# Order of the routed experts in the block list: falling rank, or three-slot and two-slot ranks in turn

## The chip, the cores and the metric

The kernel is one program on one core of a Trainium2 chip. The metric is the device time of one execution in microseconds. Three runs of the kernel before gave 2487.63, 2490.47 and 2491.78 us; the median is 2490.47 us.

## What is computed

Two layers of a decoder run over 1056 tokens (1024 of a prompt, 32 of a sample group). Each layer has a token mixer, a cross attention and a mixture of experts. Only the mixture of experts is touched here. Each token goes to two of 32 experts, so there are 2112 (token, expert) pairs in a layer:

```python
def hier_moe(h, w_rg, b_rg, w_re, b_re, w_eg, w_eu, w_ed):
    x2 = h.reshape(n, D)                                   # n tokens, D = 1024
    g_sel = jnp.argmax(x2 @ w_rg + b_rg, axis=-1)          # one group of 4
    e_logit = (x2 @ w_re + b_re) of that group             # 8 experts
    top_p, top_i = lax.top_k(jax.nn.softmax(e_logit), 2)   # two of them
    # every expert e on its own tokens xb (D_EXPERT = 256):
    hid = jax.nn.silu(xb @ w_eg[e]) * (xb @ w_eu[e])
    y_slot = hid @ w_ed[e]
    y = sum over the two experts of y_slot * gate
```

## The kernel before

**Blocks and ranks.** The pairs are sorted into blocks of 128 rows (P = 128). A block has four groups of 32 rows (GRP), and one group belongs to one expert. Each expert has a rank (`place`, lines 2575 to 2578): experts 0 to 4 are held at ranks 0 to 4 (NW = 5), and the other 27 follow by falling number of tokens. `GROUPS` (line 51) says how many groups each rank owns, whatever the data: 3 each for ranks 0 to 4, 4 for rank 5, 3 each for ranks 6 to 22, 2 each for ranks 23 to 31. These are 88 groups, so NB = 22 blocks. What does not fit goes to overflow blocks, which a layer runs only if there are any (`n_over`); the trace shows 22 blocks in either layer.

**Which blocks a rank spans.** `experts_of(n)` is the slice of `GROUPS` of block n, and `last_block(r)` the last block with rank r. In the order before, block 17 holds ranks 22 and 23, block 18 ranks 24 and 25, block 19 ranks 26 and 27, block 20 ranks 28 and 29, block 21 ranks 30 and 31.

**TensorE** (lines 1465 to 1522) runs, for block n: `gate_up(n)` (line 1484, which waits for the gate and up weights of every expert of the block, `wg_full`), `turn_h(n - 1)` (line 1494), `turn_x(n + 1)` (line 1470), `down(n - 1)` (line 1508, which waits for the down weights). VectorE (line 2654) and ScalarE (lines 1896, 1901, 1907) take the results out of PSUM beside it.

**Weights** come in on SyncE's queue. There are five buffers for gate and up weights (2048 KB each) and five for down weights (1024 KB each); rank r uses buffer r % 5. Ranks 0 to 4 are loaded ahead of the stage. The loop at lines 697 to 705 does the other 27. It is in order: for each r from 5 it waits until `gate_up` of the last block of rank r - 5 is done and loads gate and up of r (`load_gu`, line 669), then waits until `down` of the last block of rank r - 6 is done and loads down of r - 1 (`load_dn`, line 672). After the loop (lines 706 to 727, first layer) SyncE waits for the blocks of ranks 28, 29 and 27 and issues the first loads of the next layer (lines 709, 710, 516).

**Rows** are gathered for a block and scattered after it by GpSimd's indirect DMAs (lines 2874 and 2880), on a second queue.

**Slot bases.** VectorE computes for each expert the first slot of its groups, `base`, from `place` (lines 2579 to 2585), on 128x32 tiles, in the routing that precedes the stage. `step(...)` makes the next instruction wait for this one; `step.mark(...)` doesn't.

Of the kernel before, what the change touches and what calls it, by code (L numbers as in the profile page):

```python
# [20 lines left out]
ALU = mybir.AluOpType  # L21
# [26 lines left out]
NG, EPG, NE, DE = 4, 8, 32, 256  # L48
GRP = 32
NW = 5  # L50
GROUPS = [r for r, n in enumerate([3] * NW + [4] + [3] * 17 + [2] * 9) for _ in range(n)]
NB = len(GROUPS) // (P // GRP)
OVER = 24
NBLK = NB + OVER
# [124 lines left out]
def build(nc, ins, outs):  # L179

    with ExitStack() as ctx:
        def sb(name, shape, dt=F32):
            return ctx.enter_context(nc.sbuf_tensor(name, shape, dt))
# [22 lines left out]
        order_i = sb("order_i", [P, NE], I32)  # L206
# [7 lines left out]
        def view(at, *shape):  # L214
            n = int(np.prod(shape))
            v = arena[:, at:at + n]
            names = [f"a{k}" for k in range(len(shape))]
            if len(shape) == 1:
                return v
            return v.rearrange(f"p ({' '.join(names)}) -> p {' '.join(names)}",  # L220
                               **{n_: s for n_, s in zip(names[1:], shape[1:])})
# [112 lines left out]
        nov, oend, base, jump = (view(R + 2504 + 32 * k, NE) for k in range(4))  # L334
        steps8, over_f = view(R + 2632, NE, 8), view(R + 324, OVER, NE)
        beats = view(VG + 4 * D, NE, NE)
        key, place, cap, order_f, excess = (view(VG + 5 * D + NE * k, NE) for k in range(5))
# [104 lines left out]
        def experts_of(n):  # L442

            return GROUPS[n * P // GRP:(n + 1) * P // GRP]

        def last_block(e):

            return max(n for n in range(NB) if e in experts_of(n))
# [62 lines left out]
        def _(sp):  # L511
# [20 lines left out]
            for l in range(DEPTH):  # L532
# [135 lines left out]
                def load_gu(j, e):  # L668
                    sp.dma_start(w_gu[j], ins["w_gu"][bass.ds(l, 1), bass.ds(e, 1)].rearrange("a b p k n -> p (a b k) n")).then_inc(wg_full[j][0], 16)

                def load_dn(j, e):
                    sp.dma_start(w_dn[j], ins["w_dn"][bass.ds(l, 1), bass.ds(e, 1)].rearrange("a b p k n -> p (a b k) n")).then_inc(wd_full[j][0], 16)
# [23 lines left out]
                held = None  # L696
                for r in range(NW, NE + 1):
                    if r < NE:
                        e = sp.value_load(order_i[0:1, r:r + 1], min_val=0, max_val=NE - 1)
                        sp.wait_ge(gu_done, last_block(r - NW) + 1)  # L700
                        load_gu(r % NW, e)
                    if r > NW:
                        sp.wait_ge(dn_done, last_block(r - 1 - NW) + 1)
                        load_dn((r - 1) % NW, held)
                    held = e
# [1278 lines left out]
        def _(dve):  # L1984
            step = Steps(dve, dve_step)
# [35 lines left out]
            for l in range(DEPTH):  # L2021
# [20 lines left out]
                u = pr[:, 0:2, :]  # L2042
# [23 lines left out]
                step.sync()  # L2066
                inv = con("pool_inv")
                fresh = [ds_[rows, k, :, POOL_BUF:E] for rows, k, _, ds_ in groups]
                for (rows, k, s_, _), f in zip(groups, fresh):
                    step.mark(dve.tensor_scalar(s_[rows, k, 0:SEQ], s_[rows, k, 0:SEQ], inv[rows, k:k + 1], None, ALU.mult))  # L2070
                    step.mark(dve.tensor_scalar(f, f, inv[rows, k:k + 1], None, ALU.mult))
                step.sync()
                for (rows, k, s_, _), f in zip(groups, fresh):
                    step.mark(dve.tensor_tensor(a[rows, k, 0:SEQ], s_[rows, k, 0:SEQ], u[rows, k, 0:SEQ], ALU.subtract))
                    last = dve.tensor_tensor(a[rows, k, SEQ:TOK].rearrange("p (b t) -> p b t", b=DB), f,
                                              dbuf[rows, k, :, POOL_BUF:E], ALU.subtract)
# [14 lines left out]
                for k in range(2):  # L2091
                    step.mark(dve.scalar_tensor_tensor(out=pr[:, 2 + k, :], in0=pr[:, 2 + k, :], scalar=gain("g_qn", k),
                                                       in1=rstd[:, 0, :], op0=ALU.mult, op1=ALU.mult))
                dve.scalar_tensor_tensor(out=pr[:, 4, :], in0=pr[:, 4, :], scalar=gain("g_kvn"), in1=rstd[:, 1, :],
                                         op0=ALU.mult, op1=ALU.mult).then_inc(lat_norm, 1)
# [195 lines left out]
                for lv, z in enumerate((2, 1)):  # L2291
                    e = d_e[:, lv, :].rearrange("p (n z) -> p n z", z=2 * z)
# [34 lines left out]
                for b in range(DB):  # L2327
                    if b == 5:
# [3 lines left out]
                                             in1=ps[:, STATE_BANKS[b % len(STATE_BANKS)], 0:GW], op0=ALU.mult,  # L2332
                                             op1=ALU.add).then_inc(st_ready, 1)
# [90 lines left out]
                if l == 0:  # L2424
                    dve.wait_ge(mstd_ready, 1)
                    step(dve.reciprocal(mem_r, mem_r))
                    for k in range(KT):
                        last = dve.scalar_tensor_tensor(out=mem_n[:, k, :], in0=mem[:, k, :], scalar=gain("g_mem", k), in1=mem_r,
                                                        op0=ALU.mult, op1=ALU.mult)
# [148 lines left out]
                step(dve.tensor_reduce(place, beats, AX, ALU.add))  # L2578
                step.mark(dve.tensor_scalar(cap, place, float(NW), float(GRP), ALU.is_equal, ALU.mult))
                step.mark(dve.tensor_scalar(jump, place, float(NW + 18), float(GRP), ALU.is_ge, ALU.mult))  # L2580
                step.mark(dve.tensor_scalar(base, place, float(NW), float(GRP), ALU.is_gt, ALU.mult))
                step(dve.tensor_scalar(nov, place, -float(NW + 18), 0.0, ALU.add, ALU.max))
                step.mark(dve.scalar_tensor_tensor(out=cap, in0=cap, scalar=float(3 * GRP), in1=jump, op0=ALU.add, op1=ALU.subtract))
                step(dve.scalar_tensor_tensor(out=base, in0=place, scalar=float(3 * GRP), in1=base, op0=ALU.mult, op1=ALU.add))
                step.mark(dve.scalar_tensor_tensor(out=base, in0=nov, scalar=-float(GRP), in1=base, op0=ALU.mult, op1=ALU.add))
                step(dve.tensor_tensor(excess, counts, cap, ALU.subtract))
                step(dve.tensor_tensor(steps8, excess.unsqueeze(2).broadcast_to([P, NE, 8]),
                                       con("steps").unsqueeze(1).broadcast_to([P, NE, 8]), ALU.is_gt))
# [128 lines left out]
                for t in range(NT + 2):  # L2717
                    if t in BY_DVE:
# [3 lines left out]
                                                 in1=comb[0:m, t % 3, :], op0=ALU.mult, op1=ALU.add).then_inc(c_ready, 1)  # L2722
                    if t >= 1:
                        u = t - 1
# [321 lines left out]
```

## Time and profile before

| what | us |
|---|---|
| median of three runs | 2490.47 |
| the profiled execution, its own time | 2477.46 |
| its span in the trace | 2475.7 |
| TensorE matmul, busy | 2301.5 (93%) |
| TensorE weight load, busy | 1359.3 (55%) |
| VectorE, busy | 1168.0 (47%) |
| ScalarE, busy | 657.2 (27%) |
| GpSimd, busy | 480.7 (19%) |

The granted TensorE clock is 0.979 of full over the span. The DMA engines are busy at a tenth to three tenths of their time in most of the span, and at nine tenths or more in two stretches, which are the two expert stages (about 942 to 1215 us and 2160 to 2433 us). In those the page shows 406 to 423 GB/s. A row of the timeline has the start in us, the duration in us, engine, line, operation, tiles and count. A row of the chain has the start, the duration and what the end of the span was waiting for there; "issue" is time for which the trace shows no releaser on another engine.

### The profile page before, as it was taken

How to read it: one execution, taken by the hardware profiler on the slowest of the kernel's cores; microseconds unless marked ns; L12 is line 12 of the kernel's file. 1: busy time of each engine (PE TensorE's matmuls, PEld its weight loads, DVE VectorE, ACT ScalarE, POOL GpSimd, SP SyncE). 2: the span in 40 equal slices, each digit the busy share in tenths (PEclk: the TensorE clock that was granted, in tenths of full speed). 3: DMA queues.
4: the chain of work that ended last, by engine and by line, in shares of the span. 5: the costliest groups of instructions: out<-in, count | busy, mean ns of one | idle time of the engine just before them, and what ended most of it. 6: DMA issues, size and time to landing. Idle time of an engine off the chain costs nothing.

```text
span 2475.7 us, 41476 instructions
## 1 busy us (share of the span) xinstructions
PE 2301.5 (93%) x17596; PEld 1359.3 (55%) x17596; DVE 1168.0 (47%) x2072; ACT 657.2 (27%) x1404; POOL 480.7 (19%) x590
## 2 busy tenths in 40 slices
PE   8999998889999999999899999988799999999984
PEld 5644565656666664333366456666566675733332
DVE  2455556874232354333263655568742342633334
ACT  1023554422012230111130335544220032211113
POOL 6003423520100001111260034235100000011113
PEclk9999999989999999999999999999899999999997
DMA  5001001163142148999840010011621411799996
GB/s 196 11 20 28 15 12 44 44 247 133 36 164 86 68 163 328 406 422 423 335 142 11 20 30 12 12 44 47 257 88 44 154 69 68 270 358 410 423 415 258
DMA packets 80288, 390.82 MB, mean 158 GB/s; under 512 B 20942, under 2 KB 25164, under 8 KB 60588
## 3 DMA queue, kind: packets, MB, share of 16 engines
q1 hardware_dynamic: 61948, 309.38, 32.5%
q0 software_dynamic: 17568, 76.57, 8.1%
q8 instruction: 143, 2.34, 0.4%
q10 hardware_dynamic: 576, 2.10, 0.2%
q14 instruction: 53, 0.43, 0.1%
HBM read 355.31 MB, written 41.41 MB: 160 GB/s over the span
## 4 chain that ended last, share of the span: by engine, by line
PE 76%; DVE 9%; issue 5%; ACT 3%; PEld 2%; DMA 2%; POOL 1%; POOLq 1%; PEldq 1%; SPq 0%; ACTq 0%; DVEq 0%
PE ps L1484 13%; PE ps L801 9%; PE ps L824 8%; PE ps L1508 6%; PE ps L1392 5%; PE ps L972 5%; PE ps L892 5%; PE ps L1192 3%; PE ps L984 2%; PE ps L950 2%; PE ps L1000 2%; PEld ps L824 2%; DVE arena L2225 2%; PE ps L1470 2%; PE ps L1214 1%
## 5 line engine op out<-in xcount | busy, mean ns | idle before, releaser
L1484 PE MATMUL ps<-arena 128*32 128x512 f32 x2304 | 316.9, 602 | 22.6 <-issue 16.8
L824 PE MATMUL ps<-arena,ring 128*128 128x352 f32 x936 | 277.9, 459 | 1.0 <-ACTq L489 1.0
L801 PE MATMUL ps<-x,ring 128*128 128x352 f32 x768 | 231.6, 463 | 11.1 <-DMA x<-in_x 9.6
L824 PEld LDWEIGHTS ps<-arena,ring 128*128 128x128 f32 x936 | 177.7, 190 | 99.4 <-ACTq L489 1.2
L2654 DVE COPY arena<-ps 128x1024 f32<-128x1024 f32 x44 | 53.9, 1224 | 336.9 <-PE ps L1470 336.9
L801 PEld LDWEIGHTS ps<-x,ring 128*128 128x128 f32 x768 | 146.9, 192 | 93.2 <-issue 13.3
L1484 PEld LDWEIGHTS ps<-arena 128*32 128x32 f32 x2304 | 92.4, 111 | 187.1 <-issue 187.1
L1508 PE MATMUL ps<-arena 128*32 128x512 f32 x1408 | 160.2, 595 | 3.8 <-ACT arena L1901 3.8
L2874 POOL DMA_INDIRECT arena<-xrow,arena x46 | 46.8, 1017 | 591.5 <-DVE arena L2629 319.9
L972 PE MATMUL ps<-arena 96*128 96x512 f32 (+3 forms) x384 | 144.9, 487 | 0.0
L1392 PE MATMUL ps<-arena,ring 128*128 128x352 f32 x384 | 117.7, 463 | 1.6 <-DVE arena L2487 1.6
L1484 PE MATMUL ps<-ring,arena 128*32 128x512 f32 x512 | 116.0, 607 | 0.0
L1670 ACT ACTIVATE ring<-ps 128x512 f32<-128x512 f32 (+2 forms) x192 | 87.7, 489 | 104.1 <-PE ps L984 104.1
L892 PE MATMUL ps<-arena,x 128*128 128x512 f32 x256 | 112.9, 601 | 2.2 <-ACT arena L1618 2.2
L1192 PE MATMUL ps<-arena 64*32 64x256 f32 x2560 | 90.2, 414 | 24.1 <-DVE arena L2359 15.1
L1675 ACT ACTIVATE ring<-ps,nmax 128x128 f32<-128x128 f32 (+7 forms) x128 | 94.7, 740 | 57.8 <-DVE nmax L2128 56.8
L2359 DVE STREAM_TRANSPOSE arena<-arena 128x1024 f32<-128x1024 f32 x80 | 95.9, 1227 | 24.4 <-PE ps L1192 23.1
L1896 ACT ACTIVATE arena<-ps 128x256 f32<-128x256 f32 x44 | 16.9, 383 | 329.1 <-PE ps L1484 329.1
L984 PE MATMUL ps<-consts,ring 128*128 128x128 f32 x576 | 89.7, 281 | 12.9 <-ACT ring L1670 6.5
L2127 DVE TENSOR_REDUCE nmax<-ps 128x1 f32<-128x128 f32 (+7 forms) x128 | 97.0, 758 | 4.4
L2126 DVE TENSOR_TENSOR ps<-ps,consts 128x128 f32<-128x128 f32 x128 | 38.2, 299 | 127.6 <-PE ps L972 126.5
L1392 PEld LDWEIGHTS ps<-arena,ring 128*128 128x128 f32 x384 | 71.7, 190 | 46.1 <-issue 6.8
(470 smaller groups left out, 3661.9 us busy)
## 6 DMA issues: line engine op xcount, KB each, us to landing
arena<-in_w_gu SPq DMA_DIRECT2D x52, 2048.0 KB, 14.3
arena<-in_w_dn SPq DMA_DIRECT2D x64, 1024.0 KB, 11.1
ring<-in_ring SPq DMA_DIRECT2D x56, 512.0 KB, 3.6
ring<-in_w_gu SPq DMA_DIRECT2D x12, 2048.0 KB, 13.9
arena<-yrow SPq DMA_DIRECT2D x16, 1024.0 KB, 9.3
arena<-in_mem_k SPq DMA_DIRECT2D x16, 512.0 KB, 7.2
arena<-in_mem_v SPq DMA_DIRECT2D x16, 512.0 KB, 9.2
xrow<-arena SPq DMA_DIRECT2D x16, 512.0 KB, 8.5
```

Of the source, the lines that this page charges most:

```text
L801: mm = pe.matmul(ps[:, PIECE_BANKS[n % len(PIECE_BANKS)], 0:CH], ring[:, j % RING, k, :], x[:, k, tok], start=k == 0, stop=k == KT - 1)
L824: mm = pe.matmul(ps[:, (j % 2) * NCH + c, 0:CH], ring[:, j // per, (j % per) * units + k, :], src[:, k, tok], start=k == k0, stop=k == uni ...
L892: mm = pe.matmul(ps[:, 6 + t % 2, :], x[:, k, t * P:t * P + m], wvg[:, k, :], start=k == 0, stop=k == KT - 1)
L972: mm = pe.matmul(ps[:, bank + at // 512, 0:end - at], q_h[0:QK, b, qb * P:(qb + 1) * P], k_h[0:QK, b, at:end], start=True, stop=True)
L984: mm = pe.transpose(ps[:, bank, (kb % 4) * P:(kb % 4 + 1) * P], prob[:, e, kb * P:(kb + 1) * P], ident)
L1192: mm = pe.matmul(ps[ND * g:ND * (g + 1), 4 + 2 * (n % 2) + h, 256 * x:256 * (x + 1)], q8[b][x][r, n, :], ct[r, m % NCT, 8 * g:8 * (g + 1), ...
L1392: mm = pe.matmul(ps[:, (j % 2) * NCH + c, 0:CH], ring[:, slot, (j % 2) * XH + k, :], co[:, k, tok], start=k == 0, stop=k == XH - 1)
L1484: mm = pe.matmul(ps[r, 2 + n % 2, :], xb_t[:, n % 2, k, r], w_gu[e % NW][:, k, :], start=k == 0, stop=k == KT - 1, skip_group_check=True)
L1508: mm = pe.matmul(ps[r, 4 + f, :], h_t[:, k, r], w_dn[e % NW][:, k, f * 512:(f + 1) * 512], start=k == 0, stop=k == 1, skip_group_check=True)
L1675: act.activation(prob[:, e, 0:w], ps[:, 2 * e:2 * e + 2, :].rearrange("p a n -> p (a n)")[:, 0:w], ACT.Exp, bias=nmax[:, e, 1:2], scale=ML ...
L2127: step(dve.reduce_max(nmax[:, e, 0:1], sc, AX))
L2359: dve.transpose(ct[:, m % NCT], keys).then_inc(ct_ready, 1)
```

## The change

`GROUPS` is built from a list of ranks, `RANKS`: 0 to 5 as before, then in turn a three-group rank, a two-group rank, a three-group rank (6, 23, 15, 7, 24, 16, ... 14, 31). Eight groups, so two blocks, hold such a triple. In what follows "position" is the index in this list; buffers, `experts_of`, `last_block` and the load order go by position. The number of groups of each rank, NB, and the bytes loaded are the same.

```diff
-GROUPS = [r for r, n in enumerate([3] * NW + [4] + [3] * 17 + [2] * 9) for _ in range(n)]
+RANKS = list(range(NW + 1)) + [r for u in range(9) for r in (6 + u, 23 + u, 15 + u) if u < 8 or r != 23]
+GROUPS = [at for at, r in enumerate(RANKS) for _ in range(4 if r == NW else 2 if r >= 23 else 3)]
@@ SyncE, the loop over the weight loads
-                        e = sp.value_load(order_i[0:1, r:r + 1], min_val=0, max_val=NE - 1)
+                        e = sp.value_load(order_i[0:1, RANKS[r]:RANKS[r] + 1], min_val=0, max_val=NE - 1)
@@ VectorE, slot bases
-                step.mark(dve.tensor_scalar(base, place, float(NW), float(GRP), ALU.is_gt, ALU.mult))
-                step(dve.tensor_scalar(nov, place, -float(NW + 18), 0.0, ALU.add, ALU.max))
+                step.mark(dve.tensor_scalar(base, place, 15.0, float(-67 * GRP), ALU.is_ge, ALU.mult))
+                step(dve.tensor_scalar(nov, place, float(5 * GRP), float(-29 * GRP), ALU.mult, ALU.add))
                 step.mark(dve.scalar_tensor_tensor(out=cap, in0=cap, scalar=float(3 * GRP), in1=jump, op0=ALU.add, op1=ALU.subtract))
-                step(dve.scalar_tensor_tensor(out=base, in0=place, scalar=float(3 * GRP), in1=base, op0=ALU.mult, op1=ALU.add))
-                step.mark(dve.scalar_tensor_tensor(out=base, in0=nov, scalar=-float(GRP), in1=base, op0=ALU.mult, op1=ALU.add))
+                step(dve.scalar_tensor_tensor(out=base, in0=jump, scalar=-66.0, in1=base, op0=ALU.mult, op1=ALU.add))
+                step(dve.scalar_tensor_tensor(out=base, in0=nov, scalar=0.0, in1=base, op0=ALU.max, op1=ALU.add))
+                step.mark(dve.scalar_tensor_tensor(out=base, in0=place, scalar=float(3 * GRP), in1=base, op0=ALU.mult, op1=ALU.add))
```

The two block lists, from block 12 on (before: ranks, after: positions):

| block | before | after |
|---|---|---|
| 12 | 15 16 16 16 | 17 17 17 18 |
| 13 | 17 17 17 18 | 18 18 19 19 |
| 14 | 18 18 19 19 | 20 20 20 21 |
| 15 | 19 20 20 20 | 21 21 22 22 |
| 16 | 21 21 21 22 | 23 23 23 24 |
| 17 | 22 22 23 23 | 24 24 25 25 |
| 18 | 24 24 25 25 | 26 26 26 27 |
| 19 | 26 26 27 27 | 27 27 28 28 |
| 20 | 28 28 29 29 | 29 29 29 30 |
| 21 | 30 30 31 31 | 30 30 31 31 |

## Rows read from the trace of the kernel before

**Rows 1.** The page, part 4: shares of the chain that ended last.

```profile
PE 76%; DVE 9%; issue 5%; ACT 3%; PEld 2%; DMA 2%; POOL 1%; POOLq 1%; PEldq 1%; SPq 0%; ACTq 0%; DVEq 0%
```

**Rows 2.** Timeline of TensorE, block 2 of the first layer.

```profile
963.43 7.05 PE L1484 MATMUL ps<-arena 128*32 128x512 f32 x64
970.41 0.44 PE L1494 MATMUL ps<-consts,arena 128*128 128x128 f32 x2
970.69 1.04 PE L1470 MATMUL ps<-consts,arena 128*128 128x128 f32 x8
971.66 3.64 PE L1508 MATMUL ps<-arena 128*32 128x512 f32 x32
```

**Rows 3.** Engines and DMA by stretches of both stages; columns in the first line.

```profile
core 0: us, PE busy (x) PEld busy (x) DVE busy (x) ACT busy (x) POOL busy (x), PEclk, DMA share, GB/s
1000.03:1058.43 58.40, 58.40 (x534) 20.46 (x530) 20.13 (x25) 8.72 (x15) 10.15 (x10) 1.00 1.01 411
1058.43:1186.91 128.48, 122.66 (x1084) 42.94 (x1080) 40.26 (x50) 17.48 (x30) 21.32 (x21) 0.97 1.01 422
2217.70:2264.42 46.72, 46.72 (x432) 16.37 (x424) 16.10 (x20) 6.98 (x12) 8.11 (x8) 1.00 1.00 406
2264.42:2404.58 140.16, 133.89 (x1190) 46.37 (x1182) 44.28 (x55) 19.21 (x33) 23.36 (x23) 0.98 1.01 423
942.23:1000.03 57.80, 56.39 (x512) 20.53 (x516) 20.13 (x25) 7.37 (x13) 8.40 (x9) 1.00 0.89 344
```

**Rows 4.** The chain in order of time, blocks 19 to 21, first layer.

```profile
1162.18 2.47 issue
1164.65 8.77 PE ps L1484 x64
...
1178.23 3.35 issue
...
1195.16 2.38 issue
1197.54 7.11 PE ps L1484 x64
```

**Rows 5.** The chain in order of time, block 21, second layer.

```profile
2413.34 2.38 issue
2415.72 7.11 PE ps L1484 x64
```

**Rows 6.** Line 669 alone, first layer, gate and up load of rank 21.

```profile
L669 SPq DMA_DIRECT2D arena<-in_w_gu x1: 338/338/338, 1093.4 to 1093.4; - x1
...
DMA to landing us min/median/max: 16.6/16.6/16.6
```

**Rows 7.** Line 669 alone, first layer, gate and up load of rank 30.

```profile
L669 SPq DMA_DIRECT2D arena<-in_w_gu x1: 338/338/338, 1165.1 to 1165.1; - x1
...
DMA to landing us min/median/max: 24.9/24.9/24.9
```

**Rows 8.** Line 669 alone, second layer, gate and up load of rank 30.

```profile
L669 SPq DMA_DIRECT2D arena<-in_w_gu x1: 338/338/338, 2382.9 to 2382.9; - x1
...
DMA to landing us min/median/max: 25.1/25.1/25.1
```

**Rows 9.** Line 709 alone: the first load of the next layer.

```profile
L709 SPq DMA_DIRECT2D arena<-in_wxv x1: 362/362/362, 1195.8 to 1195.8; - x1
...
DMA to landing us min/median/max: 12.9/12.9/12.9
```

**Rows 10.** Timeline of TensorE after the first layer's last block.

```profile
1217.78 13.99 PE L1547 MATMUL ps<-arena 128*128 128x512 f32 x32 [3.23 <-issue]
```

**Rows 11.** Timeline of VectorE in the routing of the first layer.

```profile
915.49 0.19 DVE L2585 SCALAR_TENSOR_TENSOR arena<-arena 128x32 f32<-128x32 f32 x1
915.60 0.20 DVE L2586 TENSOR_TENSOR arena<-ring,arena 128x32 f32<-128x32 f32 x1
...
928.68 1.36 DVE L2621 TENSOR_TENSOR ring<-arena 128x1152 bf16<-128x1152 f32 x1
```

**Rows 12.** Timeline of TensorE, what waits for that last instruction.

```profile
930.54 0.54 PE L1457 MATMUL ps<-arena,ring 128*128 128x92 bf16 x9
```

## Prediction

> **What bounds the kernel now.** I read the page's chain first: TensorE carries 76% of it and DMA 2% [rows 1], so for most of the span only TensorE's own work counts. The change touches the two expert stages alone, so the question is what ends last there. The timeline of one block in steady state shows line 1484 at 963.43, and the four pieces of a block end with line 1508 at 971.66 + 3.64 us, less a small overlap with the next block [rows 2]. From block 2 to the end of block 18, where the chain shows the first wait, at 1162.18, are 17 blocks: 198.75 / 17 = 11.69 us a block [rows 2, 4]. In all these blocks TensorE has no gap (58.40 us busy of 58.40) [rows 3]. Then the windows: the DMA engines are busy at 1.01 of their time from block 5 on, and move 411, then 422 GB/s; in the second layer 406, then 423 [rows 3]. Only in blocks 0 to 4 is there room (0.89, 344 GB/s) [rows 3]. So two resources are near their limit together. Last the end of the stage: the chain has three waits ahead of line 1484, 2.47, 3.35 and 2.38 us, ahead of blocks 19, 20 and 21 [rows 4], and the granted clock falls there, for the first time in the stage (0.97 on the mean of the long stretch, 1.00 before it) [rows 3]. What they wait for is weights. Rank 27 is the last expert of block 19, rank 31 of block 21, so I take the start of those blocks, 1164.65 and 1197.54, as the landings of gate and up of ranks 27 and 31. In the second layer block 21 starts at 2415.72 after 2.38 us of waiting [rows 5].
>
> Without waits block 21 would start at 963.43 + 19 x 11.69 = 1185.5. It starts at 1197.54, so the weights cost 12.0 us in this layer, about 24 us in both. This is what a better order could hope for. The next part asks how much of it this order gets.
>
> **What the change moves.** It evens out the demand: before, 17 three-group ranks ask for four experts in three blocks, and the last 4.5 blocks ask for two experts each; after, it is 1.5 experts per block all through. It also gives every position from the fifth on a distance of three blocks from the release of its buffer to its first use, where ranks 27, 29 and 31 had two. But it takes no byte away. The loads stand in SyncE's queue in the same order (gate and up of r, then down of r - 1), each as long as before, and from block 5 on the DMA engines have no free time [rows 3]. So the key reading is this: in a saturated stream the landing of load number r depends on the bytes ahead of it, not on when it was issued. An earlier release makes the queue longer, not the landing earlier. That holds as long as releases do not starve the queue. They don't: when block 20 waits for position 30, blocks up to 19 have released everything.
>
> How much earlier can landings get? Only by what the stream left unused. Up to block 4 the releases of both orders are the same, so blocks 0 to 4 give nothing. From block 5 (position 12 is released there; rank 12 was only at block 6) the queue is fuller. The stretch 1000.03 to 1058.43 ran at 411 where 422 was reached later: 58.4 x 11 / 422 = 1.5 us. In the second layer 46.72 x 17 / 423 = 1.9 us [rows 3]. I take 1.7 us, with 0 as the lower end (the queue was not empty there, only less dense) and 4.1 us as the end at which the result changes sign (below).
>
> Now the same landings against the new list. In the first layer gate and up of rank 30 was issued at 1165.1 and landed 24.9 us later, at 1190.0; rank 31's landed at 1197.54 at the latest, 7.5 us behind [rows 4, 7]. Before, both belong to block 21, and block 20 (ranks 28, 29) had begun without them. After, position 30 is already needed by block 20. So block 20 cannot start before 1190.0 - 1.7 = 1188.3, and block 21 comes one period after it, since TensorE needs 11.69 us for a block: 1188.3 + 11.7 = 1200.0. Position 31 has long landed then (1195.8). Block 21 started at 1197.54, so it is 2.4 us later. In the second layer: 2382.9 + 25.1 = 2408.0 [rows 8]; 2408.0 - 1.9 + 11.7 = 2417.8 against 2415.72 [rows 5]: 2.1 us later. Together 4.5 us slower.
>
> Are other blocks later than this? Block 18 now needs position 27, landed at 1164.65 - 1.7 = 1162.9; two periods from there lead to 1186.3 for block 20, under 1188.3. Block 14 needs position 21: 1093.4 + 16.6 = 1110.0, less 1.7 is 1108.3 [rows 6], while TensorE could start at 963.43 + 12 x 11.69 = 1103.7. So the first long wait, 4.6 us, comes already at block 14; six periods from 1108.3 lead to 1178.4, again under 1188.3. The waits come earlier and are not gone: 4.6 us at block 14 and the rest at 16, 18 and 20, which bring the next pair's second expert, 14.5 us in all (1200.0 - 1185.5) against 12.0 us now.
>
> What follows block 21 is the same work in both and is not costed again. One thing is moved there. SyncE issues the next layer's first loads after `down(19)`. Before, that was at 1195.8, and the first landed after 12.9 us, with TensorE using it at 1217.78 [rows 9, 10]. After, `down(19)` follows `gate_up(20)` at once, so it ends at about 1188.3 + 11.7 = 1200.0; add 0.6 for the issue and 12.9, and the load is there at 1213.5, before TensorE's use at about 1220.2. The reserve shrinks from 9 to 6.7 us. Nothing is paid; if the queue were slow, each us over that would be.
>
> **The clock.** After the wait of 2.47 us line 1484 took 8.77 us instead of 7.05 [rows 2, 4], 1.7 us more, part of it at the lower of the clock's two levels (1.2 for 2.4 GHz), and after that of 2.38 us ahead of block 21 it took 7.11 [rows 4]. Before, the slow blocks lay under the DMA's time and cost nothing. After, they cost nothing at blocks 14 to 18 either: a slow block 18 gives 1162.9 + 2 x 11.69 + 1.7 = 1188.0, just under 1188.3. Only if block 20 itself runs slow is it paid, 1.7 us per layer. Its wait is 0.3 to 2.0 us by the above, shorter than 2.38, so I take 0 and keep 3.4 us for the range.
>
> **VectorE's part.** One 128x32 instruction more in a chain of dependent ones; such a one lasts 0.19 us, and starts come 0.1 to 0.22 us apart [rows 11], so 0.1 to 0.22 us a layer. The chain's end for TensorE is line 2621, done at 930.04, and line 1457 starts at 930.54, held by TensorE's own work ahead of it [rows 11, 12]. The cover is 0.5 us, so 0. Without that cover it would be 0.4 us in both layers. The changed register index of the load costs nothing.
>
> **The sum.** 2.4 + 2.1 = 4.5 us over the profiled execution's 2477.46 us gives 2482.0. That execution is 13 us below the median of the runs, and I carry the difference over: 2490.47 + 4.5 = 2495.0 us.
>
> **Rivals.**
> Slower by more. Either the stream has nothing to give back (0 for 1.7 us), or block 20 runs at the lower clock. It decides from a wait ahead of block 20 of about 2.4 us. Price: 2 x 1.7 to 2 x 3.4 us more, so 2498.5 to 2502. For it: the share was already 1.01 in the stretch at 411 GB/s [rows 3]. Against: in the second stretch the same share moved 422.
> No change. The stream gives back 4.1 us a layer (1190.0 + 11.7 - 1197.54), for instance since GpSimd's gathers and scatters fall behind the loads while TensorE waits, so that fewer bytes stand before position 30. A late scatter alone would be 512 KB or less, at 422 GB/s up to 1.2 us. Time 2490 to 2493.
> Faster. A queue that is never short raises the rate itself. If the rate rises by 4% over the 187 us from block 5, landings come 7.2 us earlier: position 30 at 1182.8, block 21 at 1194.5, 3.0 us earlier, so 6 us in both layers: 2484.5. It decides from 4.1 us, or 2.2% of rate. Against it: the rows with the longest queue stay at 422 and 423 [rows 3].
> The Trainium skill (DMA: Bandwidth & Descriptors, Specifications) puts the ceiling of the fabric at 435 GB/s, 3% above the 422 of the trace. If a fuller queue reached that, as an estimate from that page, position 30 would land 5.6 us earlier, at 1184.4, and block 21 start at 1196.1, 1.4 us earlier than now; the trace, which holds 422 with its longest queue, does not bear it out.
> The same page (Queues, rings and completion order) says that transfers on one queue need not complete in the order of issue. Here rank 30's landing at 1190.0 and rank 31's at 1197.54 are in order, 7.5 us apart; were they to land together, at 1195.8, block 21 would start at 1207.5 by that rule, 10 us later than now in a layer. In both layers that is 2510 us; I give it 2 in 100, a part of the slower rival's chance, and the rows' order speaks against it.
> That the order does not do what it says (bases and blocks apart) would put pairs into overflow blocks, at over 11.69 us each. The new bases work out (place 6 at slot 608, place 23 at 704, place 15 at 768), so I give it nothing.
>
> **Chances.** Forecast and its neighbourhood, 2493 to 2498: 0.55. Slower by more: 0.23. No change: 0.12. Faster: 0.10. Measurement of this kernel tells about 0.2% (5 us) from no change. The forecast lies just inside that, so its 0.55 splits 0.33 to "same" and 0.22 to "slower": faster 0.10, same 0.45, slower 0.45. The range goes from 2486 (into the faster rival) to 2502 (the slower rival with the clock).
>
> **What would show it.** In the trace after: waits ahead of line 1484 at blocks 14, 16, 18 and 20 in place of 19 to 21, none ahead of block 21; a landing of position 30 near 1188, relative to a stage start of 942.23; a stretch from block 5 to 9 at 420 GB/s or more; time to landing up to 25 us in the middle of the stage; the stage 2 to 3 us longer. The prediction is wrong if the DMA rate after block 5 rises above 430 GB/s, or if position 30 lands at 1186 or earlier: then the order wins. It is also wrong if block 20's line 1484 lasts 8.7 us.

## The result, and the profile after

The changed kernel takes 2498.81 us (median of 8 runs, 2493.29 to 2505.46) against 2488.13 us for the kernel before (8 runs): ratio 1.0041, 95% interval 1.0026 to 1.0055. It is 10.7 us slower. The prediction was 2495.0 us, 4.5 us slower, with 2486 to 2502 us as its range.

The profiled execution spans 2493.5 us, 17.8 us more than before's. Not all of this is the change: the profile of before lay 13 us under its median. So I compare the expert stages, and in them the stretch from the start of `gate_up` of block 2 (nothing waits before it) to that of block 21. The lines of the changed kernel are one higher than before's: 1485 is 1484. Where a block starts without a wait, the chain counts it from the end of the work before it, 0.2 us after its first matmul in the timeline. Differences below are taken from the timeline, where block 21 of the changed kernel starts at 1204.83 and 2433.91.

Timeline of TensorE in the changed kernel, start of block 2 in the first and in the second layer:

```profile
965.76 1.47 PE L1485 MATMUL ps<-arena 128*32 128x512 f32 x12
...
2194.94 1.47 PE L1485 MATMUL ps<-arena 128*32 128x512 f32 x12
```

The chain of the changed kernel in order of time, first layer, blocks 12, 14, 18, 20 and 21 (answers to [rows 4]; block 16, not shown, waited 0.45 us):

```profile
1082.74 2.57 issue
...
1108.88 3.71 issue
1112.59 9.63 PE ps L1485 x64
...
1162.73 3.98 issue
1166.71 9.88 PE ps L1485 x64
...
1193.08 0.04 issue
1193.12 7.07 PE ps L1485 x64
...
1205.01 6.91 PE ps L1485 x64
```

The same in the second layer (answers to [rows 5]):

```profile
2311.93 3.08 issue
...
2340.27 1.24 issue
...
2365.07 3.66 issue
2368.73 7.07 PE ps L1485 x64
...
2392.30 3.37 issue
2395.66 9.80 PE ps L1485 x64
...
2421.95 0.26 issue
2422.21 7.07 PE ps L1485 x64
...
2434.10 6.91 PE ps L1485 x64
```

The waits of blocks 19, 20 and 21 are gone. There are waits at blocks 12, 14, 16 and 18 in their place, each a block whose last group belongs to an expert that no earlier block needed, and none ahead of block 21. Yet block 21 starts 1204.83 - 965.76 = 239.1 us after block 2, where before it was 1197.54 - 963.43 = 234.1 us [rows 2, 4]. In the second layer it is 239.0 us against 234.5 us (before, block 2 started at 2181.23). That is 5.0 and 4.5 us. A third piece is in the second layer's block 0, whose gate and up took 8.8 us instead of 7.1, 1.7 us more. Together 11.1 us, against 10.7 us in the medians. The rest of the 17.8 us of the two profiled executions lies outside the stages: 2.3 us ahead of the first and 4.7 us between block 21 and the next layer's block 0 (967.2 us against 962.5). That rest is not the order's: the falling order with small loads (below) starts its first stage at 947.0 us and has 968.1 us between the two, more than the changed kernel in both places.

Engines and DMA by stretches, changed kernel, cut as in [rows 3] and shifted by its later start:

```profile
1002.35:1060.75 58.40, 58.40 (x534) 20.46 (x530) 20.13 (x25) 8.73 (x15) 10.15 (x10) 1.00 1.01 424
1060.75:1189.23 128.48, 117.77 (x1015) 41.12 (x1008) 36.24 (x45) 16.48 (x29) 19.27 (x19) 0.95 1.01 420
2229.84:2276.56 46.72, 46.72 (x428) 16.37 (x424) 16.10 (x21) 6.99 (x12) 8.12 (x8) 1.00 1.01 418
2276.56:2416.70 140.14, 128.79 (x1128) 44.83 (x1120) 41.12 (x53) 18.51 (x31) 21.32 (x21) 0.96 1.01 420
944.55:1002.35 57.80, 56.39 (x512) 20.55 (x516) 20.13 (x25) 7.37 (x13) 8.42 (x9) 1.00 0.89 345
```

The columns are those of [rows 3]. The first stretch did fill up as forecast, from 411 to 424 GB/s and from 406 to 418. The later ones are at 420 instead of 422 and 423. Blocks 0 to 4 have the same room as before (0.89, 345 GB/s).

### The profile page after: what moved, and what is told of

Same layout as the page of the kernel before. It is cut to its first block, busy times and chain, and to the rows that moved or that the text cites. A ratio compares the mean times of both kernels' runs of the same rounds, so it can differ in the third digit from the quotient of the medians.

```text
span 2493.5 us, 41478 instructions
## 1 busy us (share of the span) xinstructions
PE 2320.1 (93%) x17596; PEld 1365.5 (55%) x17596; DVE 1167.9 (47%) x2074; ACT 657.6 (26%) x1404; POOL 481.5 (19%) x590
## 4 chain that ended last, share of the span: by engine, by line
PE 75%; DVE 11%; issue 5%; PEld 2%; ACT 2%; POOL 1%; DMA 1%; POOLq 1%; PEldq 1%; SPq 0%; DVEq 0%; ACTq 0%
PE ps L1485 13%; PE ps L802 9%; PE ps L825 8%; PE ps L1509 6%; PE ps L1393 5%; PE ps L973 5%; PE ps L893 4%; PE ps L1193 4%; PE ps L985 3%; PE ps L951 2%; PE ps L1001 2%; PEld ps L825 2%; DVE arena L2226 2%; PE ps L1471 2%; PE ps L1215 1%
## 5 line engine op out<-in xcount | busy, mean ns | idle before, releaser
L1193 PE MATMUL ps<-arena 64*32 64x256 f32 x2560 | 99.9, 411 | 18.5 <-DVE arena L2360 13.2
```

The source lines that it names most:

```text
L1193: mm = pe.matmul(ps[ND * g:ND * (g + 1), 4 + 2 * (n % 2) + h, 256 * x:256 * (x + 1)], q8[b][x][r, n, :], ct[r, m % NCT, 8 * g:8 * (g + 1), ...
```

## The experiments

Each run was timed beside the kernel before, on the same chip. "From block 2" is the start of a block less that of block 2 in the same stage. Theory A is the prediction's: weights land at times that a saturated stream fixes, and an order costs what it makes a block wait.

**The tail alone.** The kernel before, with one three-group rank moved to the end:

```diff
-GROUPS = [r for r, n in enumerate([3] * NW + [4] + [3] * 17 + [2] * 9) for _ in range(n)]
+RANKS = list(range(22)) + list(range(23, 32)) + [22]
+GROUPS = [at for at, r in enumerate(RANKS) for _ in range(4 if r == NW else 2 if r >= 23 else 3)]
@@ slot bases, two more terms
+                step(dve.scalar_tensor_tensor(out=base, in0=jump, scalar=-3.0, in1=base, op0=ALU.mult, op1=ALU.add))
+                step(dve.tensor_scalar(nov, place, 22.0, float(18 * GRP), ALU.is_equal, ALU.mult))
+                step.mark(dve.tensor_tensor(base, base, nov, ALU.add))
```

> Falling order as in the kernel before, with one rank moved: rank 22, the last of three groups, goes to position 31. Block 20 then needs position 30 and block 21 ends in a three-group expert; blocks 0 to 16 are as before. Theory A (weights land at times fixed by a saturated stream, and an order costs what it makes a block wait for a late landing): block 20 starts at the landing of position 30, 7.5 us ahead of position 31's, and block 21 one period of 11.7 us later, so each stage ends 4.2 us later, 8.4 us in all: ratio 1.0034. Rival B (it is the mixing of three- and two-group experts that costs, through a less even stream or the clock falling again and again in the middle of the stage): nothing is mixed before the last blocks, so within 2 us of before.

Measured: 2506.96 us, ratio 1.0073 (1.006 to 1.0087), some 18 us slower, where 8.4 were expected. Its chain, first layer, blocks 20 and 21; block 2 started at 970.45:

```profile
1193.91 3.08 issue
1196.99 8.61 PE ps L1485 x64
...
1210.40 6.91 PE ps L1485 x64
```

Block 20 starts at 1196.99 - 970.45 = 226.5 us from block 2. The landing of rank 30 in before was at 1190.0 - 963.43 = 226.6 [rows 7]. In the second layer it is 227.6 against 226.8. The load itself had been issued 7.4 and 8.4 us later than before. So the landing stood where theory A had it, and rival B falls: one rank moved at the tail, nothing mixed, costs more than the whole change. What was missing in the expectation is the clock. Block 20 now stands on the path after a wait, and its line 1485 took 8.61 us and, in the second layer, 9.21 instead of 7.07. Block 21 is 5.7 and 7.0 us later than before's in the two stages. The remaining 5 us of the 18 are outside this stretch: its first layer's block 0 was slow too, 1.6 us, and from block 21 to the next layer's block 0 this trace has 972.4 us, where the changed kernel and the runs below have 966.6 to 969.3. Why that part is longer is open.

**Two-group ranks first.** Against the kernel before; `GROUPS` and the load loop go by `RANKS` as in the changed kernel, and the lines between are left out:

```diff
+RANKS = list(range(6)) + list(range(23, 32)) + list(range(6, 23))
@@ slot bases
-                step.mark(dve.tensor_scalar(base, place, float(NW), float(GRP), ALU.is_gt, ALU.mult))
+                step.mark(dve.tensor_scalar(base, place, float(NW), float(19 * GRP), ALU.is_gt, ALU.mult))
+                step.mark(dve.scalar_tensor_tensor(out=base, in0=jump, scalar=-69.0, in1=base, op0=ALU.mult, op1=ALU.add))
```

> Ranks 0 to 5, then the nine two-group ranks, then the seventeen three-group ranks. No mixing, and all distances from release to use short at the start. Theory A, by the landings of the trace before and 11.7 us a block: waits at blocks 7, 8 and 10 (5 to 8 us each), block 21 starts 8 us later than before in each stage: 16 us more in all, ratio 1.0065. Rival B (mixing costs): within 2 us of before. A third, that the stream gains from being filled earlier (two experts are released per block from block 5 on): under 8 us more.

Measured: 2502.02 us, ratio 1.0051 (1.0036 to 1.0066), 12.7 us slower. The chain of its first layer has waits of 4.19 us at block 7, 1.18 at block 8 (not shown) and 6.34 at block 10:

```profile
1030.33 4.19 issue
1034.52 9.94 PE ps L1485 x64
...
1074.66 6.34 issue
1081.00 8.89 PE ps L1485 x64
...
1212.51 6.91 PE ps L1485 x64
```

Block 21 starts 241.2 us from block 2 (971.14), and 241.8 in the second layer. Expected was 234.1 + 8 = 242. So block 21 is 7.1 and 7.3 us later; the ratio says 12.7 where these add to 14.4, and 16 had been expected. Nothing is mixed here either, so rival B, which had it within 2 us of before, falls again. The third guess, that a stream filled earlier gains, falls by its size (under 8 us). Landings did move on the way: position 14 came 2.7 and 4.3 us earlier than before, position 27 2.1 and 3.7 us. But the landing that decides, position 17 for block 10, came at 109.8 us from block 2 as before (110.5 against 111.6 in the second layer), and positions 30 and 31 within 1.3 us of before.

**The clock kept.** The changed kernel, with

```diff
                 def gate_up(n, experts):
+                    if n in (12, 14, 16, 18):
+                        keep_clock(7, 10)
```

> The changed kernel with ten small matmuls into an unused bank ahead of the weight wait of blocks 12, 14, 16 and 18 (about 2.2 us, inside waits of 2.6 to 4 us). They change no output. Theory A with the clock as the second term: line 1485 takes 7.1 us in blocks 14 and 18 instead of 9.6 to 9.9; block 20 then waits for its landing, so only 1 us comes back in the first layer and 2 us in the second: 7 us over before instead of 10. Rival B (the falls of the clock are the whole loss): the time of before. Rival C (the clock costs nothing): 10 us over before, as the changed kernel.

Measured: 2500.04 us, ratio 1.0042 (1.0026 to 1.0058), as the changed kernel, where theory A had 3 us less. Rival B, with the time of before, falls; rival C, that the clock costs nothing, had this time. The chain in its first layer (line 778 is the filler, 1487 gate and up; block 2 started at 966.84):

```profile
1163.84 2.43 PE ps L778 x20
1166.27 1.07 issue
1167.35 7.07 PE ps L1487 x64
...
1179.23 6.87 PE ps L1487 x64
...
1190.91 3.16 issue
1194.07 8.48 PE ps L1487 x64
```

Block 18 is fast (block 14 too, at 7.08), and all that they gain stands again as a wait of 3.16 us ahead of block 20, which starts 227.2 us from block 2 (227.9 in the second layer). The clock of the middle blocks is therefore no part of the loss: block 20 waits for position 30. In the first layer it then ran slow itself (8.48), 1.4 us more. With the waits of 3.16 and 3.03 us the landing of position 30 is read directly, 0.6 us later than before's in the first layer and 1.0 us in the second, and not 1.7 us earlier.

**Later loads.** The changed kernel, with

```diff
-                        sp.wait_ge(gu_done, last_block(r - NW) + 1)
+                        sp.wait_ge(gu_done, last_block(r - NW) + (2 if r >= 12 else 1))
```

> The changed kernel, but each gate and up load from position 12 on is issued one block (11.7 us) later than its buffer comes free. Theory A (the landings are set by the bytes ahead in a stream that is always full, not by the issue): position 30 still lands some 227 us after the start of block 2, block 20 starts with it, the time is within 3 us of the changed kernel (10 us over before), only the time from issue to landing falls by some 11 us. Rival F (an issue moves its landing): landings up to 11.7 us later, blocks wait for them all through, 10 to 23 us over the changed kernel.

Measured: 2510.56 us, ratio 1.0097 (1.0082 to 1.0111), 12 us over the changed kernel's median (14 us by the two ratios). Its stage in numbers, first layer, from block 2 to block 20:

```profile
967.20:1202.80 235.60, 219.24 (x1912) 76.66 (x1904) 73.21 (x92) 32.50 (x55) 36.54 (x36) 0.96 0.97 391
```

Position 30 landed 235.6 us from block 2 instead of 227.3, in the second layer 231.6. The stream was no longer full: 391 GB/s, where the changed kernel has 413 from block 2 to block 20. Theory A as I wrote it fell here, and rival F had the size. An issue does move the landing as soon as the queue ahead of it can run dry. What the theory may keep is narrower: between the release times of before and after, both early enough to keep the DMA engines at 1.01, the landing stays within 2 us (positions 12 to 30 landed between 2.0 us earlier and 0.7 us later than before). One load shows it, gate and up of position 18, issued at 1070.0 before and 1060.7 after. Line 669 of before, then line 670 of after:

```profile
L669 SPq DMA_DIRECT2D arena<-in_w_gu x1: 338/338/338, 1070.0 to 1070.0; - x1
...
DMA to landing us min/median/max: 12.6/12.6/12.6
```

```profile
L670 SPq DMA_DIRECT2D arena<-in_w_gu x1: 338/338/338, 1060.7 to 1060.7; - x1
...
DMA to landing us min/median/max: 24.5/24.5/24.5
```

That is 1082.6 - 963.4 = 119.2 us from block 2 before, and 1085.2 - 965.8 = 119.4 after, though issued 11.7 us earlier by the same measure. In the second layer it landed 1.0 us earlier.

**Small loads, in both orders.** Each gate and up load from position 5 on cut to half, so the outputs differ from those of before (code shortened):

```diff
-                    sp.dma_start(w_gu[j], ...)
+                    sp.dma_start(w_gu[j][:, 0:k, :], ...)      # k = KT // 2 in the loop
```

> The kernel before with every gate and up load from rank 5 on cut to its first half (1024 KB for 2048); the other half of the buffer keeps the values of an earlier expert, so the experts' outputs differ. The stream has room then. Theory A: no block waits for weights, block 21 starts 222 us after block 2 (19 periods of 11.69) instead of 234; 24 us less than before in all.

> The changed kernel with the same cut as in the run with the small loads in falling order (outputs of the experts differ likewise). Theory A (the order costs only by late landings): the same as that run, 24 us less than the kernel before and 34 less than the changed kernel, within 1 us of it in the two stages. Rival B (mixing costs by itself, or the longer chain of slot bases does): the changed order stays 5 us or more behind.

Measured: falling order 2465.36 us, ratio 0.9914 (0.99 to 0.9928), 22 us less than before; the new order 2460.97 us, ratio 0.9897 (0.9883 to 0.9912), 27 us less. Windows from block 2 to block 21, first the falling order, then the new one:

```profile
968.20:1190.10 221.90, 221.90 (x2018) 77.76 (x2014) 76.49 (x96) 33.24 (x57) 37.68 (x37) 1.00 0.85 308
```

```profile
965.60:1187.60 222.00, 222.00 (x2022) 77.80 (x2018) 76.58 (x96) 33.24 (x57) 37.68 (x37) 1.00 0.84 314
```

TensorE has no gap in either, and both need 222 us, the 19 periods of the prediction. The whole stages are equally long, 260.1 us in each layer of both. With room in the stream the order costs nothing, and so rival B falls: the order's cost lies in late landings. That the new one is 4 us ahead in the medians is outside the stages, and its interval overlaps the other's.

**First ranks with two groups.** This tries the room that the DMA engines have in blocks 0 to 4. It holds where the experts of ranks 0 to 4 have at most 64 tokens, as here; more would go to overflow blocks.

```diff
-GROUPS = [r for r, n in enumerate([3] * NW + [4] + [3] * 17 + [2] * 9) for _ in range(n)]
+GROUPS = [r for r, n in enumerate([2] * NW + [4] + [3] * 18 + [2] * 8) for _ in range(n)]
@@ slot bases (thresholds NW + 19 for NW + 18, and)
+                step(dve.tensor_scalar(nov, place, float(NW), -float(GRP), ALU.min, ALU.mult))
+                step(dve.tensor_tensor(base, base, nov, ALU.add))
+                step(dve.tensor_scalar(nov, place, float(NW), -float(GRP), ALU.is_lt, ALU.mult))
+                step(dve.tensor_tensor(cap, cap, nov, ALU.add))
```

> Falling order, but ranks 0 to 4 have two groups each instead of three (their experts have at most 64 tokens here) and rank 23 three: 84 groups, 21 blocks. The buffers of ranks 0 to 4 come free earlier, while the DMA engines still have room (344 GB/s of 422 in blocks 0 to 4 of before). Theory A: rank 31 lands some 8 us earlier in each layer and the last block starts with it: 16 us less in all (12 to 20). Rival D (TensorE's work is the bound): one block of 11.7 us less in each layer and the waits stay: 23 us less. Rival E (the last landings are set by the late releases): the waits grow by what the block saves, within 3 us of before.

Measured: 2480.49 us, ratio 0.9969 (0.9957 to 0.9981), 7.7 us faster than before, half of the 16 that were expected and outside their 12 to 20; rival D (23 us) and rival E (within 3 us) fall too. Blocks 0 to 4, both layers, then the chain ahead of the last block (block 2 at 967.91):

```profile
945.20:1003.00 57.80, 56.39 (x500) 20.06 (x504) 19.44 (x24) 6.37 (x12) 8.42 (x9) 0.97 0.94 379
2165.60:2223.40 57.80, 56.39 (x512) 20.53 (x516) 20.13 (x25) 7.39 (x13) 8.43 (x9) 1.00 0.99 400
```

```profile
1192.93 4.12 issue
```

The early room was used, 379 and 400 GB/s instead of 344. The last landing came at 229.1 us from block 2 and in the second layer 227.8, which is 5.0 and 6.7 us earlier than before's. Of this the clock took back some 2 us a layer, since the last block ran at 8.8 and 9.4 us after its wait of 4.1 and 5.5 us.

**The same, with the clock kept for the last block.**

```diff
+                    if n == NB - 1:
+                        keep_clock(7, 14)
```

> Ranks 0 to 4 at two groups (21 blocks), with fourteen small matmuls into an unused bank ahead of the last block's weight wait (3.1 us of a wait of 4.1 and 5.5 us). Theory A with the clock as second term: the last block's gate and up take 7.1 us instead of 8.8 and 9.4, 4 us less in all than without them, so 12 us under before. If the clock is no term of the path: 8 us under before, as without them.

Measured: 2476.83 us, ratio 0.9964 (0.995 to 0.9978), 9.0 us faster than before by the ratio. The interval, 5 to 12 us, holds both the 12 us of theory A and the 8 us of no effect. The chain of its first layer (line 777 is the filler, 1486 gate and up):

```profile
1191.90 3.32 PE ps L777 x28
...
1196.00 7.11 PE ps L1486 x64
```

The last block ran at 7.11 us, in both layers. From the first `gate_up` to the last `down` the stages are 266.9 and 266.3 us long, where the kernel before had 272.3 and 272.7: 11.8 us less. Without the filler they had 270.6 and 268.4 us, of which 1.5 us is a slow block 0 in the first layer that the filler does not touch; the last block alone took 1.7 and 2.4 us less with it. By the ratios the filler is worth only 1.3 us and the two intervals overlap, so its size rests on the trace alone. The two versions with two groups for the first ranks are the fastest here that load everything, and they keep the falling order.

**Slow bases.** Ten more dependent instructions of VectorE in the kernel before, where the change adds one:

```diff
+                for _ in range(10):
+                    step(dve.tensor_scalar(nov, place, 1.0, 0.0, ALU.add, ALU.max))
```

> The kernel before with ten more dependent 128x32 instructions of VectorE ahead of the excess (their result is not used), 0.22 us each by the start-to-start times in the trace, 2.2 us a layer. The change adds one. If the cover of 0.5 us that the trace of before shows ahead of line 1457 is real, 1.7 us of them reach TensorE in a layer, 3.4 us in all; if VectorE's chain is on the path, 4.4 us; if the rows' way out (line 684) and back sets the time, 0. One instruction is then worth at most 0.2 us a layer.

Measured: 2493.89 us, ratio 1.0018 (1.0006 to 1.003), 4.5 us more. From the scan at the head of the chain to the start of block 0 are 947.5 - 914.5 = 33.0 us here, 942.2 - 911.1 = 31.1 in before and 944.6 - 913.6 = 31.0 in after; in the second layer 33.0, 31.8 and 31.0. So ten instructions cost 1.2 to 1.9 us a layer, and the one of the change nothing that shows. The interval, 1.5 to 7.5 us, holds both 3.4 and 4.4 us, so the cover of 0.5 us is neither shown nor refuted.

## Why the prediction was right and wrong

Right: the bound, the direction and the mechanism. DMA limits both stages from block 5 on, the waits move to blocks 12 to 18 and disappear ahead of block 21, and block 20 must wait for position 30. The forecast had the waits at blocks 14 to 20 and missed the one at block 12 (2.57 and 3.08 us), which needs position 18; it cost nothing, since block 20 decides. Block 14's wait was forecast at 4.6 us and was 3.71 (1.24 in the second layer); position 21 landed 1112.59 - 965.76 = 146.8 us from block 2, against 1110.0 - 963.4 = 146.6 before [rows 6]. VectorE's instruction cost nothing, and the first loads of the next layer stayed covered: the first landed 8.8 us after its issue at 1205.1, 10.3 us before its use, where 6.7 had been forecast, and TensorE waited 2.4 us ahead of line 1548, less than the 3.23 of before [rows 10]. The rule of the Trainium skill (DMA: Bandwidth & Descriptors, Queues, rings and completion order) that transfers on a queue may complete out of order did not bring the forecast's 2510 us: positions 30 and 31 landed in order, 7.9 us apart.

Wrong: the size, 4.5 us for 10.7. The median of 2498.8 us is inside the range, but it is where the rival "slower by more" stood (2498.5 to 2502, chance 0.23), and not in the neighbourhood of the forecast (2493 to 2498, 0.55). The rival's first form, that the stream gives nothing back, is what the trace shows. The step that failed is "How much earlier can landings get? ... I take 1.7 us". The stretch from block 5 to 9 did carry more, 424 for 411 GB/s, as this step had it. Some of that reached the landings on the way: position 23 came 1.4 us earlier than before (1.1 in the second layer), position 27 0.3 and 1.7 us. But position 30 landed 0.7 and 0.4 us later (0.6 and 1.0 us with the clock kept), not 1.7 and 1.9 us earlier. This term alone is 2.4 and 2.3 us, or 4.7 of the missing 6.2 us. Where the extra bytes went is seen in the DMA view from block 2 to the landing of position 30, before, then after, first layer:

```profile
DMA packets 12652, 93.11 MB, mean 411 GB/s; under 512 B 2688, under 2 KB 2688, under 8 KB 6269
...
q1 hardware_dynamic: 7159, 78.13, 83.3%
```

```profile
DMA packets 12439, 93.89 MB, mean 413 GB/s; under 512 B 2449, under 2 KB 2449, under 8 KB 5984
...
q1 hardware_dynamic: 7238, 79.12, 83.3%
```

By the time it landed the weight queue had moved 1.0 MB more (0.9 in the second layer), although the loads ahead of it are the same. These megabytes belong to loads behind it. An estimate from 422 GB/s makes 1.0 MB worth 2.3 us, the size of the term. The trace also has the time at which each of the 16 DMA engines finished its part of a load. For position 30, first layer, in us from block 2:

| kernel | issued | first engine done | last engine done (the landing) |
|---|---|---|---|
| before | 201.6 | 218.1 | 226.6 |
| the tail alone | 209.0 | 224.5 | 226.3 |
| changed | 198.3 | 212.6 | 227.3 |
| the clock kept | 198.3 | 212.0 | 227.1 |
| later loads | 219.3 | 233.3 | 235.6 |

An earlier issue brought the first engine forward by 5.5 us, but not the last one, and a load lands with the last. In the first four kernels the load, issued up to 11 us apart, lands within 1.0 us. At the landing, 13 engines of the changed kernel had also finished the down load behind it and 4 the gate and up of position 31, against 10 and 2 before, though those loads were issued no earlier (215.8 against 215.0). So the fuller queue was used by the engines that were ahead. The same page (Why a DMA increments its semaphore by 16 and not by 1) says that the engines of one transfer finish independently, and the trace agrees, with 8.5 us from first to last before and 14.7 after. Which engines ran ahead, and why the last one was no faster, no run here shows. The prediction also said that the releases don't starve the queue. From 1181.8 to 1185.8 us the changed kernel moved only 375 GB/s at a share of 0.93, so some engines had run out of loads (the first was done with position 30 at 1178.4, and the next load was issued at 1181.6). That did not delay position 30: with the clock kept the same stretch had 411 GB/s at 0.99, and the landing was the same.

The second missing term is the clock at the start of the second layer's stage, 1.7 us, which I had not considered. A slow block 0 came in five of the 22 profiled stages of all kernels here, four of them not of the changed kernel, so it is not shown to belong to the change. The two terms make 6.4 us, and 0.1 us a layer is the time from a landing to the start of the block. That this meets the 6.2 us of the medians so closely is luck in part: it sets one trace against medians whose interval is 6 to 14 us.

Of the clock the prediction said that slow blocks in the middle are covered and that block 20 decides. That held: block 18 was slow by 2.8 us, not 1.7, which used up the cover to the last tenth (wait of 0.04 us ahead of block 20), and with the clock kept nothing came back. Here block 20 itself ran at the upper level, which was luck too: with the clock kept, after a wait of 3.16 us, it took 8.48. A slow block 20 was a price of the slower rival, and the run with the moved tail paid it in full.

## What to carry to other kernels

Where a stream of loads is full, list the landings and lay the order of use against them: an order that evens out the demand gained nothing here, and the last blocks decided. Of the tails tried here the best was the one in which the last load but one is needed by the last block only, as the falling order has it. Gains lay where the stream had room, here in the first blocks. An earlier release only lengthened the queue, but a later one let it run dry, so neither end of "the issue doesn't matter" should be trusted without the DMA rate beside it.

## What was not expected of the hardware

The length of a wait does not tell what the clock does after it. Most waits of 2.2 to 8.0 us were followed by gate and up of 8.4 to 9.9 us, part of it at 1.2 instead of 2.4 GHz (the granted clock is 0.71 of full over the 9.88 us of block 18 and 1.00 over the 7.07 us of block 20, first layer of after); but one of 2.57 us (block 12, first layer of after) was not, a wait of 3.66 us in the second layer of after was followed by 7.07, and 3.03 us in the run with the clock kept likewise, where 3.16 us in its first layer was followed by 8.48. With ten small matmuls of 0.24 us each within the wait, gate and up took 7.1 us in all eight places where they stood; without them four of the same eight did.
